# Expert rows gathered as four choices of 32 tokens, with four value sums at once, in the tail of a hybrid decoder layer

**Trace summary.** One profiled execution on the slowest core, in us unless ns is written; L12 is line 12 of the kernel. 1 busy time (PEld: TensorE's weight loads), 2 busy tenths in 40 slices (PEclk: granted clock), 3 DMA queues, 4 the chain that ended last, 5 costly groups with the idle time before them and its releaser, 6 DMA issues.

```text
span 2349.2 us, 24066 instructions
## 1 busy us (share of the span) xinstructions
PE 1955.8 (83%) x7714; PEld 1242.1 (53%) x7730; DVE 1635.5 (70%) x3661; ACT 727.5 (31%) x1768; POOL 668.7 (28%) x628
## 2 busy tenths in 40 slices
PE   7888888989989699988899798597777777677776
PEld 5566555889867566755445686274323323222231
DVE  4677443575554999987756898887667676576764
ACT  4343221454322444433334210213222222222222
POOL 0123112000011222332322343234444434334441
PEclk9899898999999899999999999799999999999999
DMA  7243332546668989999899999999999999999996
GB/s 267 119 173 127 139 121 103 167 139 186 207 234 328 360 315 356 354 376 412 338 359 357 364 416 416 416 408 411 419 420 420 418 419 418 375 409 418 406 405 280
DMA packets 152784, 750.36 MB, mean 319 GB/s; under 512 B 21225, under 2 KB 47401, under 8 KB 83922
## 3 DMA queue, kind: packets, MB, share of 16 engines
q0 software_dynamic: 74880, 545.29, 57.8%
q1 hardware_dynamic: 77778, 203.53, 24.0%
HBM read 717.62 MB, written 31.07 MB: 319 GB/s over the span
## 4 chain that ended last, share of the span: by engine, by line
PE 27%; DMA 26%; DVE 17%; issue 8%; ACT 3%; POOL 0%; DVEq 0%; SPq 0%; ACTq 0%; POOLq 0%
DMA t_rows<-in_experts,t_idx 22%; PE bank L2923 8%; PE bank L2579 7%; DVE t_rows L2522 6%; PE bank L2621 3%; DVE t_fin L2541 3%; PE bank L2581 2%; PE bank L2582 2%; PE bank L2583 2%; DMA wring<-in_w_merge 1%; DVE t_mixed L2324 1%; DMA wring<-in_w_gla 1%; PE bank L2734 1%; ACT t_diag L2234 1%; PE bank L2590 1%
## 5 line engine op out<-in xcount | busy, mean ns | idle before, releaser
L1985 POOL DMA_INDIRECT t_rows<-in_experts,t_idx x520 | 581.4, 1118 | 1339.8 <-PE bank L2923 759.8
L2923 PE MATMUL bank<-t_rows,t_diag 128*128 128x512 f32 (+1 forms) x1528 | 737.7, 629 | 222.3 <-ACT t_diag L2234 222.0
L2522 DVE CUSTOM_DVE_ANT_0 t_rows<-t_rows,t_hn_cur 128x1024 f32<-128x1024 f32 x520 | 632.5, 1220 | 224.6 <-DMA t_rows<-in_experts,t_idx 222.6
L2923 PEld LDWEIGHTS bank<-t_rows,t_diag 128*128 128x128 f32 (+1 forms) x1528 | 287.5, 196 | 642.8 <-ACT t_diag L2234 321.5
L2234 ACT ACTIVATE t_diag<-ident,t_gg 128x128 f32<-128x128 f32 x374 | 131.1, 395 | 434.4 <-DVE t_gg L2529 431.9
L2579 PE MATMUL bank<-t_xs,wring 128*128 128x256 f32 x1024 | 234.3, 386 | 10.4 <-ACT t_last L2019 6.3
L2579 PEld LDWEIGHTS bank<-t_xs,wring 128*128 128x128 f32 x1024 | 196.6, 194 | 48.6 <-issue 19.5
L2541 DVE SCALAR_TENSOR_TENSOR t_fin<-t_rows,t_gg,t_fin 128x1024 f32<-128x1024 f32 x138 | 177.3, 1284 | 10.7
L2221 ACT ACTIVATE t_gel<-t_hid 128x2 f32<-128x2 f32 x260 | 52.9, 203 | 419.1 <-DVE t_hid L2522 418.3
L2309 DVE TENSOR_TENSOR whl<-wring,whl 128x1024 fp32r<-128x1024 f32 x51 | 62.1, 1224 | 59.5 <-ACT whl L1998 59.4
L407 PE MATMUL bank<-xnT,ring 128*128 128x280 f32 x368 | 94.4, 414 | 0.0
(11 more groups left out here) (465 smaller groups left out, 2962.2 us busy)
## 6 DMA issues: line engine op xcount, KB each, us to landing
wring<-in_w_merge SPq DMA_DIRECT2D x80, 512.0 KB, 6.8
wring<-in_w_z SPq DMA_DIRECT2D x32, 512.0 KB, 6.6
wring<-in_w_query SPq DMA_DIRECT2D x32, 512.0 KB, 9.6
ring<-in_w_ssd SPq DMA_DIRECT2D x4, 3072.0 KB, 12.4
wring<-in_w_ssd SPq DMA_DIRECT2D x24, 512.0 KB, 7.6
t_rows<-in_experts,t_idx POOLq DMA_INDIRECT x520, 14.8
s_sst<-in_state_ssd SPq DMA_DIRECT2D x4, 2048.0 KB, 8.0
o_sssd<-s_sst SPq DMA_DIRECT2D x16, 512.0 KB, 2.7
```

The source lines that it names most:

```text
L1985: nc.gpsimd.indirect_dma_start(rows[:, n % RING, :], None, k.dram["experts"], bass.IndirectOffsetOnAxis(idx[:, u, s:s + 1], 0)).then_inc(r ...
L2522: nc.vector.tensor_tensor_reduce(out=v, in0=v, in1=hn_cur[:, r % 2, :], scale=1.0, scalar=0.0, op0=ALU.mult, op1=ALU.add, accum_out=hid[:, ...
L2923: last = nc.tensor.matmul(ps[bank][0:round_rows(r), :], diag[:, d % DIAGS, 0:round_rows(r)], rows[:, n % RING, D + half * 512:D + half * 5 ...
```

**Old kernel.**

| | before |
|---|---|
| time, median of 3 runs | 2346.42 us |
| time of the profiled execution | 2351.01 us |
| its span | 2349.2 us |
| TensorE matmuls busy | 1955.8 us (83%) |
| VectorE busy | 1635.5 us (70%) |
| ScalarE busy | 727.5 us (31%) |
| GpSimd busy | 668.7 us (28%) |
| moved by DMA | 750.36 MB, of which 545.29 MB by the queue of the gathers |
| first gather issued | 686.9 us |

**Computes.**

```python
def peer(xn, w_q, sub_keys, expert_u, expert_v):       # D_MODEL 1024, 8 heads, 128 keys, top 16
    ...
    def block(xb):
        qh = (xb @ w_q).reshape(PEER_BLOCK, PEER_HEADS, 2, PEER_DQ // 2)
        scores = jnp.einsum('thcd,chkd->thck', qh, sub_keys).astype(jnp.float32)
        sv, si = lax.top_k(scores, PEER_TOPK)
        cand = (sv[:, :, 0, :, None] + sv[:, :, 1, None, :]).reshape(PEER_BLOCK, PEER_HEADS, -1)
        cidx = (si[:, :, 0, :, None] * PEER_N_KEYS + si[:, :, 1, None, :]).reshape(PEER_BLOCK, PEER_HEADS, -1)
        best, pos = lax.top_k(cand, PEER_TOPK)
        idx = jnp.take_along_axis(cidx, pos, axis=-1)
        gate = jax.nn.softmax(best, axis=-1).astype(xb.dtype)
        hid = jax.nn.gelu(jnp.einsum('thkd,td->thk', expert_u[idx], xb), approximate=False)
        return jnp.einsum('thk,thkd->td', gate * hid, expert_v[idx])
    ...

def hybrid_layer(x, ...):
    ...
    x = x + (gate_ssd * y_ssd + gate_gla * y_gla) @ w_out
    hn = rmsnorm(x, norm2_w).reshape(b * l, D_MODEL)
    x = x + peer(hn, peer_w_q, peer_sub_keys, peer_u, peer_v).reshape(b, l, D_MODEL)
    ...
```

**Patch.**

- A gather fetches, for 32 tokens, four choices each: partition 32a + t holds choice a of token t of the group. The four groups of 32 tokens of a tile have slots of their own. The indices and gates are therefore moved between partitions by 16 small ScalarE copies a unit (task "pm"), POOL copies the indices and multiplies the gates onto a 32-column pattern (task "rg"), and the normed tokens stand four times over in `hnx`.
- The weighing matrix is 128x32 in place of 128x128. The four matmuls of a pair (two slots, two halves of the value row) write to four different groups of 32 PSUM partitions. The second bank holds the tokens rotated by 64, which the final addition undoes.
- VectorE adds no value rows any more. The multiplication of gelu by the gates on VectorE is gone, since ScalarE scales the pattern that holds the gates. A pair is weighed and added in its own turn, not after the next pair's first dot product.
- There are 8 row buffers in place of 10. The final norm's weights are loaded once.
- The samples' columns of the merged output are kept, and their output product, norm and queries go with the second half. In the first half, the second tile's products for the second output half use the weights as they come.

```diff
 WR = 4
 SPLITS = 3
 SLOTS_LO = SPLITS + 1
-RING = 10
-DIAGS = 4
+RING = 8
+DIAGS = 8
+QUART = 32
 ROUNDS = [("t", 0), ("t", 1), ("t", 2), ("t", 3), ("s", 0)]
...
+def query_width(p):
+    return 2 * P if p == 0 else HCOLS
+
+
 def parts_of(p):
-    return 3 if p == 0 else 2
+    return 2 if p == 0 else 3
 
 
 class Units:
...
+def quarter(u, s):
+
+    return 2 * (s // 8) + s % 2 if ROUNDS[UNITS[u][0]][0] == "t" else 0
+
...
-    prev = None
+
     for u in range(len(UNITS)):
+        r = UNITS[u][0]
         for g in range(SLOTS[u] // 2):
             order.append(("dot", u, g, 0))
             close_round()
-            if prev is not None:
-                weigh_pair(*prev)
             order.append(("dot", u, g, 1))
             order.append(("gelu", u, g))
+            order.append(("diag", u, g))
+            if u == last_pair[r] and r + 1 < len(ROUNDS):
+                if g == 3:
+                    order.append(("hnl", r + 1, 0))
+                if g == 7 and ROUNDS[r + 1][0] == "t":
+                    order.append(("hnl", r + 1, 1))
+            placing = g == 7 and u + 2 < len(UNITS) and ROUNDS[UNITS[u + 2][0]][0] == "t"
+            if placing:
+                order.extend(("pm", u + 2, k4) for k4 in range(2))
             order.append(("front", u, g, 0))
-            if prev is not None:
-                finish_pair(*prev)
             if g in PARTS[SLOTS[u]] and u + 2 < len(UNITS):
                 choice_part(u + 2, PARTS[SLOTS[u]][g])
             order.append(("front", u, g, 1))
-            prev = (u, g)
-    weigh_pair(*prev)
-    finish_pair(*prev)
+            finish_pair(u, g)
+            if placing:
+                order.extend(("pm", u + 2, k4) for k4 in range(2, 4))
+            if g == 4 and u + 1 < len(UNITS):
+                order.append(("rg", u + 1, 0))
+            if g == 1 and u >= 1 and ROUNDS[r][0] == "t":
+                order.append(("rg", u, 1))
+        if u == last_pair[r]:
+            closing.append([r, 1])
...
-        hn_cur = sb("hn_cur", [P, 2, D])
+        hnx = sb("hnx", [P, P // QUART, D])
         idx = sb("idx", [P, len(UNITS), TOPK], U32)
-        gates = sb("gates", [P, len(UNITS), TOPK])
+        gates = sb("gates", [P, TOPK])
+        chosen = sb("chosen", [P, 2, 2, TOPK])
+        placed = sb("placed", [P, 4, 2, TOPK])
+        spread_gates = sb("spread_gates", [P, TOPK, QUART])
+        normf = sb("normf", [P, D])
...
                 elif kind == "hnl":
-                    r = at[0]
+                    r, half = at
                     tile_kind, c = ROUNDS[r]
                     sp.wait_ge(kept[c % 2 if tile_kind == "t" else 2], 32 * (1 + (c // 2 if tile_kind == "t" else 0)))
-                    if r >= 2:
-                        sp.wait_ge(fin_done, r - 1)
-                        if not in_place(r - 2):
-                            sp.wait_ge(stored, 16 * (r - 1))
+                    if r >= 1:
+                        sp.wait_ge(dot_done, last_slot[r - 1] - (0 if half else 8))
                     if tile_kind == "t":
-                        sp.dma_start(hn_cur[:, r % 2, :], k.hn_dram[c * P:(c + 1) * P, :]).then_inc(hn_here[r % 2], 16)
+                        for tg in range(2 * half, 2 * half + 2):
+                            for k4 in range(P // QUART):
+                                sp.dma_start(hnx[k4 * QUART:(k4 + 1) * QUART, tg, :], k.hn_dram[c * P + tg * QUART:c * P + (tg + 1) * QUART, :]).then_inc(hn_here[half], 16)
                     else:
                         for h in range(P // NSAMP):
-                            sp.dma_start(hn_cur[h * NSAMP:(h + 1) * NSAMP, r % 2, :], k.hn_dram[SEQ:TOK, :]).then_inc(hn_here[r % 2], 16)
+                            sp.dma_start(hnx[h * NSAMP:(h + 1) * NSAMP, 0, :], k.hn_dram[SEQ:TOK, :]).then_inc(hn_here[half], 16)
...
                 if kind == "ga":
                     n = at[0]
                     u, s = SLOT_OF[n]
-                    pool.wait_ge(choice_done, u + 1)
                     if ROUNDS[UNITS[u][0]][0] == "s":
+                        pool.wait_ge(choice_done, u + 1)
                         pool.wait_ge(idx_moved, 16)
+                        col = s
+                    else:
+                        pool.wait_ge(idx_done, pm_of(u))
+                        col = quarter(u, s) * 4 + s % 8 // 2
                     if n < RING:
                         pool.wait_ge(unit_used, MG_LAST)
                     if n >= RING:
-                        pool.wait_ge(used if SLOT_ENGINE[n - RING] == "tensor" else acc_done, SLOT_TURN[n - RING] + 1)
+                        pool.wait_ge(used, n - RING + 1)
                     nc.gpsimd.indirect_dma_start(rows[:, n % RING, :], None, k.dram["experts"],
-                                                 bass.IndirectOffsetOnAxis(idx[:, u, s:s + 1], 0)).then_inc(row_here[n % RING], 16)
+                                                 bass.IndirectOffsetOnAxis(idx[:, u, col:col + 1], 0)).then_inc(row_here[n % RING], 16)
+                elif kind == "pm" and at[1] == 3:
+                    u = at[0]
+                    pool.wait_ge(placed_done, pm_of(u))
+                    nc.gpsimd.tensor_copy(idx[:, u, :], placed[:, u % 4, 0, :]).then_inc(idx_done, 1)
+                elif kind == "rg":
+                    u, half = at
+                    if u:
+                        pool.wait_ge(diag_done, BASE[u - 1] + 8 * half + 8)
+                    if ROUNDS[UNITS[u][0]][0] == "s":
+                        pool.wait_ge(gates_moved, 16)
+                        nc.gpsimd.tensor_tensor(spread_gates[:, 0:8, 0:NSAMP], ssel[:, :].unsqueeze(1).to_broadcast([P, 8, NSAMP]),
+                                                gates[:, 0:8].unsqueeze(2).to_broadcast([P, 8, NSAMP]), ALU.mult).then_inc(rg_done, 1)
+                    else:
+                        pool.wait_ge(placed_done, pm_of(u))
+                        for i in range(2):
+                            col = (2 * half + i) * 4
+                            last = nc.gpsimd.tensor_tensor(spread_gates[:, 8 * half + i:8 * half + 8:2, :], rep32[:, :].unsqueeze(1).to_broadcast([P, 4, QUART]),
+                                                           placed[:, u % 4, 1, col:col + 4].unsqueeze(2).to_broadcast([P, 4, QUART]), ALU.mult)
+                        last.then_inc(rg_done, 1)
...
+                elif kind == "pm":
+                    u, k4 = at
+                    act.wait_ge(choice_done, u + 1)
+                    if u >= 4:
+                        act.wait_ge(rg_done, rg_at[(u - 4, 1)])
+                        act.wait_ge(idx_done, pm_of(u - 4))
+                    for tg in range(P // QUART):
+                        last = nc.scalar.copy(placed[k4 * QUART:(k4 + 1) * QUART, u % 4, :, tg * 4:(tg + 1) * 4],
+                                              chosen[tg * QUART:(tg + 1) * QUART, u % 2, :, k4 * 4:(k4 + 1) * 4])
+                    if k4 == 3:
+                        last.then_inc(placed_done, 1)
                 elif kind == "gelu":
                     u, g = at
                     act.wait_ge(dot_done, N[("dot", u, g, 1)])
                     nc.scalar.activation(gel[:, 2 * g:2 * g + 2], hid[:, 2 * g:2 * g + 2], ACT.Gelu).then_inc(gelu_done, 1)
                 elif kind == "diag":
                     u, g = at
-                    r = UNITS[u][0]
-                    eye = k.ident[:, :] if ROUNDS[r][0] == "t" else ssel[:, :]
-                    act.wait_ge(gg_done, N[("gg", u, g)])
+                    w = QUART if ROUNDS[UNITS[u][0]][0] == "t" else NSAMP
+                    act.wait_ge(gelu_done, N[("gelu", u, g)])
+                    act.wait_ge(rg_done, rg_at[(u, g // 4)])
                     for s in range(2 * g, 2 * g + 2):
                         n = slot_of(u, s)
-                        if SLOT_ENGINE[n] == "vector":
-                            continue
-                        d = SLOT_TURN[n]
-                        if d >= DIAGS:
-                            act.wait_ge(used, d - DIAGS + 1)
-                        nc.scalar.activation(diag[:, d % DIAGS, 0:round_rows(r)], eye, ACT.Copy, scale=gg[:, s:s + 1]).then_inc(diag_done, 1)
+                        if n >= DIAGS:
+                            act.wait_ge(used, n - DIAGS + 1)
+                        nc.scalar.activation(diag[:, n % DIAGS, 0:w], spread_gates[:, s, 0:w], ACT.Copy, scale=gel[:, s:s + 1]).then_inc(diag_done, 1)
...
                     dve.wait_ge(row_here[n % RING], 16 * (n // RING + 1))
                     v = rows[:, n % RING, 0:D]
-                    nc.vector.tensor_tensor_reduce(out=v, in0=v, in1=hn_cur[:, r % 2, :], scale=1.0, scalar=0.0, op0=ALU.mult, op1=ALU.add,
+                    nc.vector.tensor_tensor_reduce(out=v, in0=v, in1=hnx[:, quarter(u, s), :], scale=1.0, scalar=0.0, op0=ALU.mult, op1=ALU.add,
...
-                elif kind == "acc":
-                    u, g = at
-                    r = UNITS[u][0]
```

(84 more changed lines are left out.)

144 lines of the change are left out of this document (65 added, 79 removed).

**Outcome.** Run time stayed within half a per cent, down by 0.38%.

The changed kernel takes 2341.62 us (median of 12 runs, 2330.25 to 2346.18) against 2350.16 us for the kernel before (12 runs beside them). The ratio is 0.9962, 95% interval 0.9948 to 0.9977: it is faster, by 0.4%. The profiled execution took 2345.4 us, with a span of 2343.5 us.

The account below looks back on a forecast made before the run. It took the transfers gathering expert rows to bound the kernel from 750 us on: 2346 - 25 (fuller transfers) - 11 (earlier gathers) + 6 (more bytes) + 3 (waits) = 2319 us, range 2288 to 2352.

Parts of the forecast that it names:

- transfers bind from 750 us on: From 750 us on, transfers gathering expert rows bound the kernel, not an engine; DMA share 1.01 at 412 GB/s from 1400 us.
- relieved engines would let them run fuller: From 800 to 1400 us engines hold transfers back a little, share 0.95; the shortfall is 36 us, of which 25 counted.
- the 25 us counted: Gain counted from the DMA shortfall of 0.06 of 600 us, 36 us, between 800 and 1400 us.
- four sums of 32 columns run at once: Sums on TensorE: four matmuls on four column groups run together; one after another was the strongest way to slower, about 2400 us.
- one matmul of 592 ns in place of four: Sums on TensorE: if the four run at once, a pair of choices costs about one matmul of 592 ns.
- the reloads cost 6 us for their bytes and 3 us for waits: Normed tokens loaded four times over: 2.5 MB more at 412 GB/s, 6 us; new waits at three round changes, 3 us.
- all sums on TensorE lie off the path: 138 row sums, 177 us, leave VectorE for TensorE; both loads fall where transfers bind, so nearly all is off the path.
- the first gathers come 11 us earlier: Before the first gathers, 48 matmuls of the samples at 0.23 us each leave the TensorE-bound stretch, 11 us.
- eight row buffers suffice in place of ten: Ring of eight should do: a gather is 15.4 us in flight, one every 2.5 us, that is six; rows held less time.
- moving the samples' output product, norm and queries to the second half pays by itself: Samples' 48 matmuls leave the TensorE-bound stretch before the first gathers, counted as 11 us; the move alone was not forecast separately.

**Why the prediction was wrong in its gain, and right in part.**

The forecast was 2319 us, 27 us less; the measured time is 2341.6 us, 8.5 us less in the same set of runs. The time lies inside the range of 2288 to 2352 us, the direction was right, and the gain was a third of the forecast. **The main cause: what the fuller transfers won before gather 128 of 520, 38 us (from 3.7 us behind at the first gather to 34.1 us ahead), was mostly given back by the reloads of the normed tokens at the three round changes, where one tile of 128 tokens gives way to the next. With these cut to 16 of 1024 columns, waits and order kept, the kernel took 2309.1 us in place of 2341.6, and its lead of 37.1 us at gather 128 was still 37.2 us at the last gather.** In the changed kernel that lead is 0.6 us at the last gather. Of the 5.7 us by which its profiled span is shorter, 5.1 lie behind the last gather (29.0 us against 34.1), and the forecast did not count them.

- *That transfers bind from 750 us on, and that relieved engines would let them run fuller: right.* The share rose from 0.95 to 1.00 between 800 and 1400 us, and by gather 128 the kernel was 34 us ahead, more than the 25 us counted. Not all of it is the relief: with the samples' work put back into the first half, the same gathers and sums won 21 us by then (from 7.5 us behind at the first gather to 13.3 ahead).
- *That four sums of 32 columns run at once: right, but priced too low.* A pair's eight matmul records take 1.07 us, where eight of 128 columns took 3.70 us. The forecast said one matmul of 592 ns in place of four. That is the length of one record, and each of a pair's four matmuls leaves two. The Trainium skill's page "TensorE: Matmul & The Clock Gate", in its part on packing small matmuls, has matmuls at different column tiles run concurrently, with 2.38 times for three; the trace agrees, with 3.5 times for four.
- *That the reloads cost 6 us for their bytes and 3 us for waits: wrong, and this is the step that failed most.* They cost 32.5 us. The two figures are not for the same bytes: the 6 us were for the 2.5 MB that come on top of what the kernel before loaded, and all 6 MB of the reloads at the forecast's rate are 15 us. So the price was too low by about 17 us. The bytes were priced at the full rate of 412 GB/s, but loads of 32 partitions drag down the whole stream while they fly, from about 420 GB/s to between 262 and 330. The same bytes in loads of 128 partitions gave 2318.3 us, so 23 us are the shape; reading other rows with the same shape gave 2340.0 us, so it is not the rows. The Trainium skill's page "SBUF — State Buffer", in the section on the DMA port swizzle, says that DMA bandwidth hangs on how many of 16 ports the partitions reach. By it, an aligned block of 32 partitions reaches 8 of the 16. The trace agrees that narrow loads are slow. In it the gathers in flight beside them slow down too: their 8 KB packets took 360 ns on average from 1600 to 1660 us, against 315 ns from 1700 to 1900 us, and 315 ns beside the wide loads. The wide form also has 4 loads in place of 16. Sixteen loads of 16 columns left gathers 256 to 272 at 42.3 us, the kernel before's 42.2, so their number alone costs nothing that can be seen. The size of a load remains beside the 32 partitions, so the ports are not proven.
- *That all sums on TensorE lie off the path: wrong in one stretch.* Where the second half's products stand, 7.3 us of products and about 1 us of sums now make up a pair's 8.1 us on a TensorE that is busy for 197.9 of 200 us. Before, VectorE had these sums. With the sums of 104 rows cut short the kernel took 2328.7 us, 13 us less. The forecast read TensorE's load as a mean over 600 us. From 1240 to 1440 us it was already busy for 184.8 us before, and the sums now take 30.2 us there. The kernel before had dealt the sums out between the two engines by their load, and the change dropped that.
- *That the first gathers come 11 us earlier: wrong.* The first gather came at 690.6 us against 686.9. The last of the products on the mixers' gated outputs, which both kernels have alike, began at 626.4 us before and at 633.0 us after, so the unchanged part ran 6.6 us later in this execution; in four other executions of kernels alike up to the gathers it began anywhere from 628.0 to 634.2 us. Of the 11 us of matmuls about 7 came back: from those products to the first choice it took 60.3 us before and 53.4 after, with the choice ready at 686.4 us against 686.7. Moving the indices between partitions then takes 4.2 us up to the first gather, which the forecast left out. What is left is an estimate of 3 us from these two, in place of 11.

The choice, the first copy to its partitions and the first gather, from the chain of waits and the row-buffer view of the kernel after:

```profile
686.09 0.25 DVE t_chosen L2321
686.36 0.20 ACT t_placed L2234
```

```profile
L1976 POOL DMA_INDIRECT t_rows<-in_experts,t_idx x520: 932/938/3355, 690.6 to 2314.5; - x174
```

- *That eight row buffers suffice in place of ten: nothing speaks against it.* From gather 304 to 368 the kernel takes 161.2 us, and 162.5 before. A change of the buffers alone was not tried.
- *That moving the samples' output product, norm and queries to the second half pays by itself: it does not.* With only that change on the old kernel it took 2358.0 us, and with only the rest of the change 2361.9 us, each 0.4% slower than before; together 0.4% faster. An earlier start is worth nothing where VectorE sets the pace after it: with the samples alone moved, a lead of 11.5 us at gather 16 was 0.9 us at gather 32, with VectorE busy for 38.8 of 40 us. Without the move the new gathers wait while TensorE is still full of the first half's work, from 720 to 760 us. That may be part of what they lose by gather 96; no run isolates either reason.

One loss is left. The lead over the kernel before shrank by 24 us between gathers 160 and 208 (from 33.6 to 9.8 us), and with the sums cut short still by 13 us (from 39.9 to 27.0 us). The packets of these 48 gathers' time, in the kernel before (167.6 us), the kernel after (191.2 us) and the one with short sums (180.5 us):

```profile
DMA packets 12550, 69.09 MB, mean 412 GB/s; under 512 B 1378, under 2 KB 1378, under 8 KB 6866
```

```profile
DMA packets 13778, 75.87 MB, mean 397 GB/s; under 512 B 1545, under 2 KB 1545, under 8 KB 7504
```

```profile
DMA packets 13656, 74.89 MB, mean 415 GB/s; under 512 B 1525, under 2 KB 1525, under 8 KB 7518
```

With the sums short the rate is full, and the 13 us are bytes: 5.8 MB more than before at 415 GB/s are 14 us. Of them 3.7 MB are expert rows and 2.1 MB come through the queue of the other loads. From gather 208 to 256 the kernel after wins 12 us back, where fewer other loads fall than before (10.5 MB against 13.2). So this part of the loss looks like a matter of when bytes are moved. In the kernel after, TensorE is full and the rate is 397 GB/s; against 415 that is 8 us more.

**What to carry to other kernels.**

Price a load in a transfer-bound stretch by its shape as well as its bytes: 2 MB in 16 loads of 32 partitions cost 12.6 and 13.0 us at the two round changes where transfers bind, in 4 loads of 128 partitions 3.9 and 4.5 us. When work is moved to an engine, look at its busiest stretch of the length of that work, not its mean. A DMA share of 1.0 does not say that the rate is full; read the GB/s beside it.

**What was not expected of the hardware.**

- Narrow loads slow their neighbours: 128 KB loads into 32 partitions brought the core's whole DMA rate from about 420 GB/s to between 262 and 330 at an unchanged share.
- Sixteen loads of only 32 KB, into 8 partitions each, seem to cost nearly as much: gathers 400 to 416 took 50.7 us in the kernel before, with the samples' tokens loaded there, and 41.2 us in the kernel after. No run isolates it.
- The granted clock fell to 0.50, the level of 1.2 GHz, from 1600 us on, after TensorE's busy share had dropped to 8.7 of 20 us between 1580 and 1600 us. A pair's sums went from 1.07 to 1.93 us, and the pace of the gathers stayed that of the kernel before (161.2 and 162.5 us from gather 304 to 368):

```profile
1580.00:1600.00 20.00, 8.67 (x48) 2.01 (x44) 12.85 (x30) 7.08 (x32) 13.06 (x13) 0.66 1.01 422
1600.00:1620.00 20.00, 5.81 (x25) 0.60 (x24) 10.48 (x30) 4.10 (x13) 6.42 (x8) 0.50 1.02 341
...
1660.00:1680.00 20.00, 5.80 (x24) 0.60 (x24) 14.94 (x38) 5.46 (x15) 10.50 (x10) 0.50 1.01 420
```

```profile
1704.47 1.93 PE L2940 MATMUL bank<-t_rows,t_diag 128*32 128x512 f32 x8 [3.06 <-ACT t_diag L2251]
1709.46 1.93 PE L2940 MATMUL bank<-t_rows,t_diag 128*32 128x512 f32 x8 [3.05 <-ACT t_diag L2251]
```

The second of these views is the timeline of TensorE of the kernel after; two pairs start 4.99 us apart there.
